# Attention in a fused encoder layer: score products as two row tiles, value products as two column tiles

### What does this kernel compute?

```python
proj = rms_norm(x) @ w_in + b_in            # 2048 -> 3584: q | k | v | sgu_u | sgu_v
kb, vb = band(kc), band(vc)                 # the chunk before and the own chunk: 128 keys
scores = einsum('bcqkgd,bcjkd->bckgqj', qc, kb) * HEAD_DIM ** -0.5   # chunk 0 has no chunk before it
m = maximum(max(scores, -1), sink)
p = exp(scores - m)
denom = sum(p, -1) + exp(sink - m)          # the sink only enters the sum
out = einsum('bckgqj,bcjkd->bcqkgd', p / denom, vb)
# then: spatial gating branch, two gates, merge, output projection,
# and a mixture of 32 experts (top group, top 2 in it), residual, final norm
```

### Which lines change?

The four query heads of a key/value head are numbered 0 to 3. Heads 0 and 2 now belong to one half and heads 1 and 3 to the other, and the half is b; before, b was the pair of chunks.

- q is turned 128 columns (two heads) at a time, so that one head of a pair lands on partitions 0 to 63 and the other on 64 to 127. That is two transposes per 128 tokens instead of four.
- k is written twice side by side in qkv and turned with both copies, so that kT has 128 partitions.
- The scores of half b use partitions 64b to 64b+63 of qT and kT as operands and write bank 5+b. Each product has the shape that it had; consecutive products alternate between the two halves of the partitions.
- The values' products of half b write output partitions 64b to 64b+63 of one bank; before, all wrote partitions 0 to 63. Consecutive ones alternate between the two. All wait for both probT buffers.
- ScalarE empties the values' products with two copies of 128 partitions instead of four of 64, and copies qT as 128x256 instead of 64x512. VectorE has one more maximum and one more copy of probT per key/value head.

```diff
-        qT = at("qT", 197.5, [HEAD, T // CHUNK, Q_PER_KV, CHUNK])
-        kT = at("kT", 201.5, [HEAD, T])
+        qT = at("qT", 198, [P, T // CHUNK, 2, CHUNK])
+        kT = at("kT", 200, [P, T])
...
-                    for h, w in enumerate((P, HEAD, HEAD, HEAD)):
-                        mm = pe.transpose(bank[2 + t][0:w, h * P:(h + 1) * P],
-                                          qkv[:, t, h * HEAD:h * HEAD + w], ident[:])
+                    for i in range(2):
+                        mm = pe.transpose(bank[2 + t][:, i * P:(i + 1) * P], qkv[:, t, i * P:(i + 1) * P], ident[:])
                     mm.then_inc(qkT_full, 1)
                 for t in range(TT):
-                    mm = pe.transpose(bank[4][0:HEAD, t * P:(t + 1) * P], qkv[:, t, 4 * HEAD:5 * HEAD], ident[:])
+                    mm = pe.transpose(bank[4][:, t * P:(t + 1) * P], qkv[:, t, 4 * HEAD:6 * HEAD], ident[:])
...
-                    for b in range(2):
-                        for c2 in range(2):
-                            c = 2 * b + c2
-                            for rr in range(2):
-                                o = (c2 * 2 + rr) * P
-                                q = qT[:, c, 2 * rr:2 * rr + 2, :].rearrange("p h q -> p (h q)")
...
-                                for off, k0, k1 in spans:
-                                    mm = pe.matmul(bank[5 + b][:, o + off:o + off + k1 - k0], q, kT[:, k0:k1],
-                                                   start=True, stop=True)
-                        mm.then_inc(sc_full, 1)
+                    for c in (0, 1, 2, 3):
+                        spans = {0: [(0, 0, CHUNK)], 1: [(0, 0, P)], 3: [(0, P, 2 * P)],
+                                 2: [(0, P, P + CHUNK), (CHUNK, CHUNK, P)]}[c]
+                        for off, k0, k1 in spans:
+                            for b in range(2):
+                                half = slice(b * HEAD, (b + 1) * HEAD)
+                                mm = pe.matmul(bank[5 + b][:, c * P + off:c * P + off + k1 - k0],
+                                               qT[half, c, :, :].rearrange("p i q -> p (i q)"), kT[half, k0:k1],
+                                               start=True, stop=True)
+                                if c == 3:
+                                    mm.then_inc(sc_full, 1)
...
-                for b in range(2):
-                    pe.wait_ge(pT_made, 3 * g + 2 + b)
-                    for tile in (2, 3, 0, 1):
-                        c = 2 * b + tile // 2
-                        w = CHUNK if c == 0 else P
...
-                        mm = pe.matmul(bank[3 + b][0:HEAD, tile * P:(tile + 1) * P], v, probT[b][0:w, tile, :],
-                                       start=True, stop=True)
-                    mm.then_inc(ya_t_full, 1)
+                pe.wait_ge(pT_made, 4 * g + 4)
+                for c in (1, 0, 3, 2):
+                    w = P if c else CHUNK
...
+                    for b in range(2):
+                        mm = pe.matmul(bank[3 + c // 2][b * HEAD:(b + 1) * HEAD, (c % 2) * P:(c % 2 + 1) * P], v,
+                                       probT[b][0:w, c, :], start=True, stop=True)
+                    if c % 2 == 0:
+                        mm.then_inc(ya_t_full, 1)
```

More of the change, by code:

```diff
@@ L167, in build_trunk @@
         slot_one = at("slot_one", 192.5, [P, P])
-        qkv = at("qkv", 194.5, [P, TT, (Q_PER_KV + 2) * HEAD])
-        qT = at("qT", 197.5, [HEAD, T // CHUNK, Q_PER_KV, CHUNK])
-        kT = at("kT", 201.5, [HEAD, T])
+        qkv = at("qkv", 194.5, [P, TT, (Q_PER_KV + 3) * HEAD])
+        qT = at("qT", 198, [P, T // CHUNK, 2, CHUNK])
+        kT = at("kT", 200, [P, T])
         prob = [at(f"prob{b}", 202.5 + 2 * b, [P, 4, P]) for b in range(2)]
@@ L191, in build_trunk @@
         sink_row = small("sink_row", [P, NH])
-        sinkv = small("sinkv", [P, NKV, 2, 2])
+        sinkv = small("sinkv", [P, NKV, 2, 4])
         mx = small("mx", [P, 2, 4])
@@ L585, in evac_heads @@
                 for b in range(2):
[L586 to L592, removed]
+                    act.activation(yat[:, :, b * P:(b + 1) * P].rearrange("p i (c q) -> p c i q", c=2),
+                                   bank[3 + b][:, 0:2 * P].rearrange("p (c i q) -> p c i q", c=2, i=2),
+                                   ACT.Copy).then_inc(yat_made, 1)
+                act.wait_ge(yat_made, 2 * g + 2)
                 act.activation(yaT_hi[:, bass.ds(2 * g, 2), :], yat[:], ACT.Copy).then_inc(yaT_hi_made, 1)
@@ L603, in attention_a @@
                                ACT.Copy).then_inc(qkv_made, 1)
-                act.activation(qkv[:, :, 4 * HEAD:5 * HEAD], proj[:, :, bass.ds(HEAD * g + K_OFF, HEAD)],
+                act.activation(qkv[:, :, 4 * HEAD:6 * HEAD].rearrange("p t (i d) -> p t i d", i=2),
+                               proj[:, :, bass.ds(HEAD * g + K_OFF, HEAD)].unsqueeze(2).broadcast_to([P, TT, 2, HEAD]),
                                ACT.Copy).then_inc(qkv_made, 1)
-                act.activation(qkv[:, :, 5 * HEAD:6 * HEAD], proj[:, :, bass.ds(HEAD * g + V_OFF, HEAD)],
+                act.activation(qkv[:, :, 6 * HEAD:7 * HEAD], proj[:, :, bass.ds(HEAD * g + V_OFF, HEAD)],
                                ACT.Copy).then_inc(qkv_made, 1)
@@ L609, in attention_a @@
                 for t in range(TT):
-                    act.activation(qT[:, 2 * t:2 * t + 2, :, :].rearrange("p c h q -> p h c q"),
-                                   bank[2 + t][0:HEAD, :].rearrange("p (h c q) -> p h c q", h=4, c=2),
+                    act.activation(qT[:, 2 * t:2 * t + 2, :, :].rearrange("p c i q -> p i c q"),
+                                   bank[2 + t][:, 0:2 * P].rearrange("p (i c q) -> p i c q", i=2, c=2),
                                    ACT.Copy).then_inc(qkT_made, 1)
-                act.activation(kT[:], bank[4][0:HEAD, 0:T], ACT.Copy).then_inc(qkT_made, 1)
+                act.activation(kT[:], bank[4][:, 0:T], ACT.Copy).then_inc(qkT_made, 1)
                 dense_hi(r, 2)
@@ L618, in attention_a @@
                     for tile in range(4):
-                        w = CHUNK if b == 0 and tile < 2 else P
+                        w = P if tile else CHUNK
                         act.activation(prob[b][:, tile, 0:w], bank[5 + b][:, tile * P:tile * P + w], ACT.Exp,
@@ L939, in _ @@
             dve.wait_ge(sink_in, 16)
-            for h2 in range(2):
-                rows = slice(h2 * CHUNK, (h2 + 1) * CHUNK)
-                src = sink_row[rows, :].rearrange("p (g r h) -> p g r h", g=NKV, r=2)[:, :, :, h2]
-                for c2 in range(2):
-                    order.mark(dve.tensor_copy(sinkv[rows, :, c2, :], src))
+            for i in range(2):
+                rows = slice(i * CHUNK, (i + 1) * CHUNK)
+                src = sink_row[rows, :].rearrange("p (g i r) -> p g i r", g=NKV, i=2)[:, :, i, :]
+                order.mark(dve.tensor_copy(sinkv[rows], src.to_broadcast([CHUNK, NKV, 2, 4])))
             order.wait()
@@ L969, in attention_v @@
                 dve.wait_ge(qkv_made, 3 * g + 3)
-                dve.tensor_copy(vmid[0:CHUNK, :], qkv[0:CHUNK, 1, 5 * HEAD:6 * HEAD]).then_inc(vmid_made, 1)
-                dve.tensor_copy(vmid[CHUNK:P, :], qkv[CHUNK:P, 0, 5 * HEAD:6 * HEAD]).then_inc(vmid_made, 1)
+                dve.tensor_copy(vmid[0:CHUNK, :], qkv[0:CHUNK, 1, 6 * HEAD:7 * HEAD]).then_inc(vmid_made, 1)
+                dve.tensor_copy(vmid[CHUNK:P, :], qkv[CHUNK:P, 0, 6 * HEAD:7 * HEAD]).then_inc(vmid_made, 1)
                 dense_lo(r, 2)
@@ L975, in attention_v @@
                     sc = bank[5 + b][:].rearrange("p (a k) -> p a k", a=4)
[L976 to L980, removed]
+                    steps.mark(dve.tensor_reduce(mx[:, b, 0:1], sc[:, 0:1, 0:CHUNK], AX_X, ALU.max))
+                    steps.mark(dve.tensor_reduce(mx[:, b, 1:4], sc[:, 1:4, :], AX_X, ALU.max))
                     steps.wait()
-                    sinks = sinkv[:, bass.ds(g, 1), :, :].rearrange("p a c r -> p (a c r)")
+                    sinks = sinkv[:, bass.ds(g, 1), b, :].rearrange("p a c -> p (a c)")
                     steps.link(dve.scalar_tensor_tensor(out=mx[:, b, :], in0=mx[:, b, :], scalar=SCALE, in1=sinks,
@@ L1008, in attention_v @@
                     src = bank[7 if b == 0 else 2][:].rearrange("p (a b) -> p a b", a=4)
[L1009 to L1013, removed]
+                    dve.tensor_copy(probT[b][:, 1:4, :], src[:, 1:4, :]).then_inc(pT_made, 1)
+                    dve.tensor_copy(probT[b][0:CHUNK, 0:1, :], src[0:CHUNK, 0:1, :]).then_inc(pT_made, 1)
             attention_v(0, A1, True)
@@ L1477, in scores @@
                     pe.wait_ge(qkT_made, 3 * g + 3)
-                    for b in range(2):
-                        for c2 in range(2):
-                            c = 2 * b + c2
-                            for rr in range(2):
-                                o = (c2 * 2 + rr) * P
-                                q = qT[:, c, 2 * rr:2 * rr + 2, :].rearrange("p h q -> p (h q)")
```

(29 more changed lines are left out.)

### What does the profiler show before the change?

The page is one execution under the profiler, slowest core; times in us unless marked ns, Lnnn a source line. Parts: engine busy times, 40 slices in busy tenths (PEclk is TensorE's granted clock), DMA queues, the critical chain, the costliest instruction groups (busy, mean ns, idle before and its releaser), DMA issues.

```text
span 1058.1 us, 13095 instructions
## 1 busy us (share of the span) xinstructions
PE 982.5 (93%) x5190; PEld 692.5 (65%) x5190; DVE 392.3 (37%) x532; ACT 333.4 (32%) x486; POOL 2.7 (0%) x13
## 2 busy tenths in 40 slices
PE   8999999999999999999999899998888969788885
PEld 7888888788888888888887474645262625436331
DVE  5655565565545455474443012020202002020204
ACT  5435554653343333344342111112011111101123
POOL 1000000000000000000000000000000000000000
PEclk9999999999999999999999899999998989999978
DMA  9765445458656666757668959999999999999995
GB/s 323 236 207 169 168 136 182 168 171 278 206 191 203 207 208 209 257 181 274 243 241 308 401 203 380 412 411 417 409 418 409 415 412 411 416 409 419 409 398 212
DMA packets 109362, 310.17 MB, mean 293 GB/s; under 512 B 13256, under 2 KB 14336, under 8 KB 101888
## 3 DMA queue, kind: packets, MB, share of 16 engines
q1 hardware_dynamic: 109312, 309.46, 78.2%
HBM read 307.33 MB, written 2.10 MB: 292 GB/s over the span
## 4 chain that ended last, share of the span: by engine, by line
PE 73%; DMA 18%; SPq 5%; ACT 1%; DVE 1%; issue 1%; DVEq 0%; ACTq 0%
DMA slot<-in_w_e_up 16%; PE bank L1350 15%; PE bank L1352 15%; PE bank L1351 15%; PE bank L1697 9%; PE bank L1645 6%; SPq L445 5%; PE bank L1738 2%; PE bank L1664 2%; DMA slot<-in_w_e_down 1%; PE bank L1653 1%; PE bank L1420 1%; PE bank L1488 1%; PE bank L1512 1%; PE bank L1428 1%
## 5 line engine op out<-in xcount | busy, mean ns | idle before, releaser
L869 DVE TENSOR_TENSOR wlo<-raw,whi 128x2048 fp32r<-128x2048 f32 x91 | 208.3, 2290 | 202.7 <-ACT whi L536 202.7
L536 ACT ACTIVATE whi<-raw 128x2048 fp32r<-128x2048 f32 x91 | 174.3, 1916 | 253.7 <-PE bank L1352 249.3
L1350 PE MATMUL bank<-whi,actT_hi 128*128 128x512 f32 x576 | 227.1, 394 | 1.0 <-DVE wlo L869 1.0
L1352 PE MATMUL bank<-wlo,actT_hi 128*128 128x512 f32 x576 | 224.4, 390 | 0.0
L1351 PE MATMUL bank<-whi,actT_lo 128*128 128x512 f32 x576 | 224.3, 389 | 0.0
L1645 PE MATMUL bank<-slot,xe 128*32 128x512 f32 x1024 | 130.8, 639 | 22.1 <-DMA slot<-in_w_e_up 17.9
L1350 PEld LDWEIGHTS bank<-whi,actT_hi 128*128 128x128 f32 x576 | 108.2, 188 | 24.5 <-DVE wlo L869 1.6
L1352 PEld LDWEIGHTS bank<-wlo,actT_hi 128*128 128x128 f32 x576 | 108.1, 188 | 22.8
L1351 PEld LDWEIGHTS bank<-whi,actT_lo 128*128 128x128 f32 x576 | 108.2, 188 | 21.5
L1697 PEld LDWEIGHTS bank<-sel,resid 128*128 128x128 f32 x512 | 112.6, 311 | 9.2 <-issue 7.5
L1697 PE MATMUL bank<-sel,resid 128*128 128x128 f32 x512 | 114.7, 385 | 1.0 <-DVE sel L1212 1.0
(11 more groups left out here) (212 smaller groups left out, 718.6 us busy)
## 6 DMA issues: line engine op xcount, KB each, us to landing
slot<-in_w_e_gate SPq DMA_DIRECT2D x128, 512.0 KB, 14.6
slot<-in_w_e_up SPq DMA_DIRECT2D x128, 512.0 KB, 15.5
slot<-in_w_e_down SPq DMA_DIRECT2D x64, 1024.0 KB, 19.4
raw<-in_w_gate SPq DMA_DIRECT2D x64, 512.0 KB, 4.5
raw<-in_w_in SPq DMA_DIRECT2D x56, 512.0 KB, 4.8
raw<-in_w_out SPq DMA_DIRECT2D x32, 512.0 KB, 4.8
raw<-in_w_branch_a SPq DMA_DIRECT2D x16, 512.0 KB, 4.5
raw<-in_w_branch_b SPq DMA_DIRECT2D x16, 512.0 KB, 4.6
```

The source lines that it names most:

```text
L536: return act.activation(whi[slot][:], src, ACT.Copy)
L869: dve.tensor_tensor(wlo[s][:], raw[:, k, :], whi[s][:], ALU.subtract).then_inc(lo_made, 1)
L1350: pe.matmul(o, x_hi, w_hi, start=start, stop=False)
L1352: return pe.matmul(o, x_hi, w_lo, start=False, stop=stop)
```

### How fast was the old version?

| | |
|---|---|
| median of three runs | 1057.52 us |
| the profiled execution, its own time | 1059.88 us |
| its span in the trace | 1058.1 us |
| granted TensorE clock, mean of the span | 0.97 of full speed |
| TensorE matmul busy | 982.5 us (93%) |
| TensorE weight load busy | 692.5 us (65%) |
| VectorE busy | 392.3 us (37%) |
| ScalarE busy | 333.4 us (32%) |
| DMA, share of 16 engines' span | 78.2% |

### What was predicted before the run?

TensorE was taken as the bound; transposes 0.44, values 0.8 and scores 0.7 us sum to 1.9 us per head, 7.8 us for four, less some 0.6 us on the way to the end: 1050.3 us, range 1047 to 1055.

### What happened to the run time?

Change in run time: -1.1%.

The changed kernel took 1046.26 us (median) beside 1057.03 us for the kernel before on the same chip. One of its four executions took 1350 us at a granted clock of 0.65 and is left out of what follows. The ratio of the others is 0.9894, 95% interval 0.9874 to 0.9914, which is 11.2 us less (9.1 to 13.3). The profiled execution took 1045.95 us, its span is 1044.2 us and its mean granted clock 0.973.

What follows compares the result with a forecast made beforehand.

Steps and rivals of the forecast that it cites:

- the term for the scores: Attention scores, 20 instructions at 121 ns: 0.7 us less per head, between about 1.1 us if half loads overlap and nothing.
- the 0.6 us taken off on the way to the end: Behind the attention: nearly all of the 7.8 us saved reaches the kernel's end, less some 0.6 us.
- TensorE as the bound: Stretch where the change acts: TensorE busy for the whole 31 us at full clock, so only its own pieces count.
- The turning of q, 0.44 us per head: Transposes of q: four of 8 go, at 109 ns each, from 0.87 us, saving 0.44 us per head.
- The values, 0.8 us per head: Values' products, 16 instructions in 2.18 us: run in pairs, half the streaming goes, 0.87 us, taken as 0.8 with gaps.
- these copies into slack: ScalarE's lighter copies, like VectorE's two extra operations, lie in slack beside TensorE; no saving counted for them.
- The feared other side, alternation making each load wait for a drain: 36 score and value instructions per head: 50 ns added each, 1.4 us lost per head, 1063 us; over 0.3% slower: 0.04.

### Why was the prediction wrong by a size?

The forecast was 1050.3 us with a range of 1047 to 1055; measured were 1046.26 us. The direction and the mechanism on TensorE held, the size was too small: 7.2 us forecast, 10.8 us by the medians. Two steps failed: the term for the scores was too small by 1.6 us over four heads, and the 0.6 us taken off on the way to the end should have been 0.5 us added. Another 0.5 us of the distance is no step: the forecast counts from 1057.52 us, and beside the changed kernel the kernel before took 1057.03 us.

**Main cause of the outcome.** TensorE is the bound in the attention stage, and consecutive small float32 products on different halves of its array run at the same time. For the scores: ten instructions on one half, kept apart by dense products, took 1.31 us, and twenty that alternate between the halves took 1.31 us too, against 2.42 us for twenty on one half before. For the values: 1.32 us where they alternate, 2.24 us with all of one half issued before those of the other. With scores and values both issued in such blocks and all the rest of the change kept the kernel took 1053.1 us, so 6.8 of the 10.8 us by the medians hang on the order alone; the start of the last transposes ahead of the experts puts it at 6.2 of 10.07 us. The scores' part is larger than that run shows, since adjacent blocks still overlap where they meet: 2.03 us there, 2.62 us with dense products between.

**TensorE as the bound.** The prediction took TensorE to be what sets the pace in this stage. Right between the heads: all that came off the chain per head, 2.40 us, came off the interval between heads, which went from 28.86 to 26.43 us, so the extra operations of VectorE cost nothing there.

**The turning of q, 0.44 us per head.** Right: 0.87 to 0.44 us, at the same 109 ns for each.

**The values, 0.8 us per head.** Right within 0.06 us: 2.18 to 1.32 us is 0.86 us, which is eight streams at 109 ns. The prediction drew on the experts' products, which use 32 of the array's 128 columns each and four such strips (column tiles) in turn. They were a fair witness for float32 on two halves.

**The scores, 0.7 us per head.** This is the term that was mis-sized; it measured 1.11 us. The prediction read rightly that the pace was that of the weight load: with all products on one half of the array, loads of 128 columns started 111 or 112 ns apart though most products stream only 64 columns, and with loads cut to 64 columns they started 56 to 59 ns apart. But it did not know whether loads to two row halves overlap, and took a middle between 0 and 1.1 us. With alternating products it was the upper end: 80 loads cover 4.8 us instead of 9.2 us. Over four heads this was 1.6 us. By the Trainium skill, "TensorEngine Tiling (Array Packing)", section "Key Properties", different tiles can carry out weight loads and matmuls in parallel; the trace agrees, with 4.8 us covered for 9.2. The skill's "TensorE: Matmul & The Clock Gate", section "LDWEIGHTS (loading the stationary operand)", gives the load's time in ns as its columns over 1.2, whatever its rows, by which an estimate is 107 ns for 128 columns and 53 ns for 64. The distances of the starts, 111 or 112 and 56 to 59 ns, come near it; the recorded duration of one load is 188 and 134 ns.

**"Less some 0.6 us" on the way to the end.** The prediction expected a part of the saving to get lost behind the attention. Wrong in sign. The whole 4 x 2.4 us passed, and behind the last head 0.5 us more came off than for the other heads, for there the chain runs through ScalarE, whose two copies of 128 partitions took 0.64 us instead of 1.58 us for four of 64. With four copies put back and all the rest of the change kept, that stretch took 0.94 us more and the interval between heads stayed at 26.43 us. The prediction had put these copies into slack, which is true of three heads of four. With the last head's values gone from the end of the chain, ScalarE's split of the weights ends last there (185.9 us, the values 185.3 us).

**The sum.** 4 x 2.4 us and 0.5 us are 10.1 us, and ahead of the experts the changed kernel is 10.07 us earlier. The terms of the prediction with the two corrections, 0.41 x 4 + 1.1 us, add 2.7 us to its 7.2 us and give 9.9 us. What remains to the measured 10.8 to 11.2 us lies inside the interval of 9.1 to 13.3 us and isn't explained further. The prediction's own largest terms (0.44, 0.87 and 1.1 us per head, nothing lost) make 9.6 us, or 1047.9 us from its 1057.52; so the mis-sized scores alone would not have left its range, and it took the last head's copies, the lower time of the kernel before and this unexplained rest as well.

**The feared other side, alternation making each load wait for a drain.** The prediction put 50 ns on each score and value instruction for this case. It did not happen: 1.31 us for twenty alternating instructions is 66 ns each, about half of the 121 ns of before.

### What carries over to other kernels?

Where TensorE is the bound and a product uses only 64 rows or 64 columns of the array, lay the data out so that a second, independent product falls on the other half, and issue them alternately: for the scores the second half came free here (20 instructions in the 1.31 us of 10). The layout without the order was worth much less, 3.7 us instead of 10.8, and part of that was overlap and shorter copies; what the order is worth where TensorE is not the bound no run here shows. When a disputed cost is likely to be all or nothing, forecast one of the two with its chance and let the other set the range, rather than take a middle that neither gives. And look at the last turn of a loop by itself: what is slack between turns can be on the chain behind the last.

### What did the runs show of the hardware?

- Blocks of one half each, issued next to each other, still overlapped: twenty score instructions took 2.03 us in two adjacent blocks and 2.62 us (1.31 + 1.31) with dense products between. The second block's first load started ahead of three loads of the first block (89.45 us, before those at 89.50, 89.61 and 89.72 us): TensorE reached ahead over three loads there, not over a whole block of ten.
- One copy of ScalarE out of PSUM lasted about as long on 64 partitions as on 128: 0.38 us for 64x256 and 0.37 us for 128x256. In a row the small ones were dearer still: they started 0.39 to 0.40 us apart and the two large ones 0.26 us apart, so that four halves took 1.58 us and two wholes 0.64 us. Why the distances differ is open.
- A load of 128 float32 columns let the next one start after 111 or 112 ns, one of 64 columns after 56 to 59 ns, if the stream was 64 columns. On 64 rows each, two loads to different row halves started 7 ns apart and ran side by side.
- Every pass through products whose load is 64x64, among those of 128x64, left the loads idle for about 0.17 us at each side: putting the values in blocks, with one more such pass per head, added 0.35 us of idle time per head (from 2.8 to 4.2 us over four heads).
- In a part of the program that is identical, 490 us long, profiled executions differed by up to 5 us (487.1 to 492.2 us), 3.4 us of it between two of them in one stretch of 19 us where the granted clock was 0.83 in one and 0.95 in the other. To size a change of 1%, a mark ahead of that part (10.07 us) is worth more than the difference of two spans (13.9 us).
